# A shorter expert ring and half-size weight buffers in a two-layer decoder trunk

## The diff under test

The ring has 9 slots in place of 10. The two whole weight buffers become three buffers of half a chunk, each of which is released and loaded by itself. Chunks that are read by columns are laid out by the host so that a half holds half of the columns. The buffer for kept chunks doubles: chunks 7 and 5 of layer 0, 13 and 15 of layer 1. Four chunks in place of five are staged in the ring at the start. The total of these buffers is the same, 128 KB a partition. The diff, cut to its core:

```diff
--- before.py
+++ after.py
...
-RING = 10
+RING = 9
 GROUP = 2
...
-NWB = 2
+HALVES = 3
 L0_CHUNKS = 4 + 2 + 4
...
-KEPT = (7, 13)
+KEPT = ((7, 5), (13, 15))
...
-    streamed = 0
+    halves = 0
     for layer in range(DEPTH):
...
             for c in range(CHUNKS[layer]):
-                if c == KEPT[layer]:
-                    yield "kept", layer
-                    continue
-                n = streamed
-                streamed += 1
-                if n < NWB:
-                    yield "wbuf", n
-                elif n < NWB + STAGED:
-                    yield "ring", n - NWB
+                if c in KEPT[layer]:
+                    yield "kept", layer * len(KEPT[layer]) + KEPT[layer].index(c)
+                elif layer == b == 0 and 1 <= c <= STAGED:
+                    yield "ring", c - 1
                 else:
-                    yield "wbuf", n - STAGED
+                    yield "halves", halves
+                    halves += 2
...
         gains = sb("gains", D)
-        wbuf = sb("wbuf", NWB * CH).rearrange("p (n k c) -> p n k c", n=NWB, k=KD)
+        half_buf = sb("half_buf", HALVES * CH // 2).rearrange("p (n c) -> p n c", n=HALVES)
         ring = sb("ring", RING * 2 * D).rearrange("p (r d) -> p r d", r=RING)
-        staged = ring.rearrange("p (n r) d -> p n (r d)", r=2)
-        kept = sb("kept", CH).rearrange("p (k c) -> p k c", k=KD)
+        staged = ring[:, 0:2 * STAGED].rearrange("p (n r) d -> p n (r d)", r=2)
+        kept = sb("kept", 2 * CH).rearrange("p (n c) -> p n c", n=2)
         cst = sb("cst", C_END)
...
                             sp.wait_ge(sem("bias_loaded"), 16)
-                        if t == 0:
-                            flat = wbuf[:, 0].rearrange("p k c -> p (k c)")
-                            sp.dma_start(flat[:, 0:CH // 2], w[:, 0:CH // 2]).then_inc(sem("half_chunk_in"), 16)
-                            sp.dma_start(flat[:, CH // 2:], w[:, CH // 2:]).then_inc(sem("chunk_in0"), 16)
-                        elif kind == "ring":
+                        if kind == "ring":
                             sp.dma_start(staged[:, n], w).then_inc(sem(f"staged_in{n}"), 16)
...
                                 if layer:
-                                    sp.wait_ge(sem("kept_used"), layer * NBLK)
-                                sp.dma_start(kept.rearrange("p k c -> p (k c)"), w).then_inc(sem("kept_in"), 16)
+                                    sp.wait_ge(sem(f"kept_used{n % 2}"), layer * NBLK)
+                                sp.dma_start(kept[:, n % 2], w).then_inc(sem(f"kept_in{n % 2}"), 16)
                         else:
-                            if n >= NWB:
-                                sp.wait_ge(sem("chunks_free"), n - NWB + 1)
-                            sp.dma_start(wbuf[:, n % NWB].rearrange("p k c -> p (k c)"), w
-                                         ).then_inc(sem(f"chunk_in{n % NWB}"), 16)
+                            for part in range(2):
+                                m = n + part
+                                if m >= HALVES:
+                                    sp.wait_ge(sem("halves_free"), m - HALVES + 1)
+                                sp.dma_start(half_buf[:, m % HALVES], w[:, part * CH // 2:(part + 1) * CH // 2]
+                                             ).then_inc(sem(f"half_in{m % HALVES}"), 16)
                         t += 1
...
-                if n % GROUP == 0:
+                if n >= RING and (n - RING) % GROUP == 0 or n == RING:
                     for rows in range(2):
-                        pool.wait_ge(sem(f"pairs_summed{rows}"), n // GROUP + 1)
+                        pool.wait_ge(sem(f"pairs_summed{rows}"), (n - RING) // GROUP + 1 + AHEAD)
                 if n % TOPK == 0:
                     pool.wait_ge(sem("idx_ready"), n // TOPK + 1)
-                if n < RING and n % 2 == 0:
+                if n < 2 * STAGED and n % 2 == 0:
                     pool.wait_ge(sem("staged_free"), n // 2 + 1)
...
-            def next_chunk():
+            class Chunk:
+                def __init__(self, kind, n, by_rows):
+                    self.kind, self.n, self.by_rows, self.seen = kind, n, by_rows, -1
+                    if kind == "kept":
+                        pe.wait_ge(sem(f"kept_in{n % 2}"), 16 * (n // 2 + 1))
+                    if kind == "ring":
+                        pe.wait_ge(sem(f"staged_in{n}"), 16)
+                def half(self, part):
+                    m = self.n + part
+                    if self.kind == "halves":
+                        if part > self.seen:
+                            self.seen = part
+                            pe.wait_ge(sem(f"half_in{m % HALVES}"), 16 * (m // HALVES + 1))
+                        return half_buf[:, m % HALVES]
+                    flat = kept[:, self.n % 2] if self.kind == "kept" else staged[:, self.n]
+                    return flat[:, part * CH // 2:(part + 1) * CH // 2]
+                def __getitem__(self, key):
+                    k = key[1]
+                    if self.by_rows:
+                        return self.half(k // (KD // 2)).rearrange("p (k c) -> p k c", k=KD // 2)[:, k % (KD // 2)]
+                    part, first = divmod(key[2].start, CW // 2)
+                    return self.half(part).rearrange("p (k c) -> p k c", k=KD)[:, k, first:first + P]
+                def first_half_read(self, ins):
+                    if self.kind == "halves":
+                        ins.then_inc(sem("halves_free"), 1)
+            def next_chunk(by_rows=True):
                 kind, n = HOMES[chunks[0]]
                 chunks[0] += 1
-                if chunks[0] == 1:
-                    pe.wait_ge(sem("half_chunk_in"), 16)
-                    return wbuf[:, 0]
-                if kind == "kept":
-                    pe.wait_ge(sem("kept_in"), 16 * (n + 1))
-                    return kept
-                if kind == "ring":
-                    pe.wait_ge(sem(f"staged_in{n}"), 16)
-                    return staged[:, n].rearrange("p (k c) -> p k c", k=KD)
-                pe.wait_ge(sem(f"chunk_in{n % NWB}"), 16 * (n // NWB + 1))
-                return wbuf[:, n % NWB]
+                return Chunk(kind, n, by_rows)
...
-                kind = HOMES[chunks[0] - 1][0]
-                pe.sem_inc(sem({"ring": "staged_free", "wbuf": "chunks_free", "kept": "kept_used"}[kind]), 1)
+                kind, n = HOMES[chunks[0] - 1]
+                pe.sem_inc(sem({"ring": "staged_free", "halves": "halves_free", "kept": f"kept_used{n % 2}"}[kind]), 1)
...
                                     stop=last and k == tiles[-1])
+                    if k == KD // 2 - 1 and w is not dtw:
+                        w.first_half_read(ins)
                     if tick is not None and k % 2 and k < tiles[-1]:
...
                                         start=k == 0, stop=k == KD - 1)
+                    if j == 1 and len(tiles) > 2:
+                        w.first_half_read(ins)
                 return ins
...
                     pe.wait_ge(sem("dve_full"), jobs["dve"])
-                    pe.sem_inc(sem("staged_free"), 2)
+                    pe.sem_inc(sem("staged_free"), 1)
+                    chunk_free()
                     return
...
                                    bcT[:, (d - 4) * 4:(d - 3) * 4].rearrange("p g t -> p (g t)"), 4)
-                    w = next_chunk()
+                    w = next_chunk(by_rows=False)
                     out = fill("act")
...
                                 ins = pe.matmul(out_z, hnT[:, k], w[:, k], start=k == 0, stop=k == KD - 1)
+                                if k == KD // 2 - 1:
+                                    w.first_half_read(ins)
                     if g < SG and g % 2:
...
                     if hd % 2 == 0:
-                        w = next_chunk()
+                        w = next_chunk(by_rows=False)
                     out = fill("act")
...
                     ins.then_inc(sem("act_full"), 1)
-                    if hd % 2:
+                    if hd % 2 or w.kind == "halves":
                         chunk_used("act")
...
+def by_column_halves(chunks):
+    n = len(chunks)
+    return chunks.reshape(n, P, KD, 2, CW // 2).transpose(0, 1, 3, 2, 4).reshape(n, P, CH)
 def tiles_last(v):
...
         consts[:, C_GAIN + layer * KD:C_GAIN + (layer + 1) * KD] = tiles_last(a["attn_norm"][layer])
-    weights = [chunked(np.concatenate([q_and_k, pooled, v], axis=1)), chunked(a["even_w_out"][0]), chunked(a["peer_w_q"][0]),
-               chunked(w_in[:, SI:SI + XBC]), chunked(w_in[:, 0:SI]), chunked(a["ssm_w_out"][0]),
-               chunked(a["peer_w_q"][1])]
+    weights = [chunked(np.concatenate([q_and_k, pooled, v], axis=1)), chunked(a["even_w_out"][0]), by_column_halves(chunked(a["peer_w_q"][0])),
+               by_column_halves(chunked(w_in[:, SI:SI + XBC])), chunked(w_in[:, 0:SI]), chunked(a["ssm_w_out"][0]),
+               by_column_halves(chunked(a["peer_w_q"][1]))]
```

(9 more changed lines are left out.)

## The computation

```python
for layer in range(2):
    hn = rmsnorm(h, attn_norm[layer])
    h = h + (pool_attention_mixer if layer == 0 else ssd_mixer)(hn, ...)
    h = h + peer_ffn(rmsnorm(h, ffn_norm[layer]), w_q, sub_keys, expert_u, expert_v)

def peer_ffn(h, ...):                # for each block of n = 128 tokens
    q = x @ w_q                      # (n, 8 heads, 2, 128)
    s = q . keys                     # scores against 2 x 128 keys, top 16 of each
    idx, gate = top16_of_pair_sums(s), softmax(best)
    u = expert_u[idx]                # (n, 8, 16, 1024), gathered rows
    act = gelu(u . x)
    return sum((gate * act) * expert_v[idx])     # gathered rows again
```

## Where the time went without the edit

| | before |
|---|---|
| time, median of 3 runs (lowest to highest) | 1641.1 us (1640.09 to 1644.71) |
| the profiled execution's own time | 1642.93 us |
| its span in the profile | 1641.1 us |
| moved by DMA | 665.99 MB, mean 406 GB/s |
| busy: TensorE (PE) / VectorE (DVE) / ScalarE (ACT) | 1191.8 / 1174.9 / 522.6 us |
| GpSimd (POOL) waiting for TensorE before it issued a gather | 789.8 us |
| chain that ended last, by share | DMA 30%, PE 28%, DVE 26%, ACT 7%, issue 7%, POOL 2% |

### Profiler output for the unedited kernel

One profiled execution on the slowest core, in us unless ns is written; L12 is line 12 of the kernel. 1 busy time (PEld: TensorE's weight loads), 2 busy tenths in 40 slices (PEclk: granted clock), 3 DMA queues, 4 the chain that ended last, 5 costly groups with the idle time before them and its releaser, 6 DMA issues.

```text
span 1641.1 us, 21546 instructions
## 1 busy us (share of the span) xinstructions
PE 1191.8 (73%) x7384; PEld 579.4 (35%) x7384; DVE 1174.9 (72%) x3348; ACT 522.6 (32%) x1207; POOL 590.9 (36%) x525
## 2 busy tenths in 40 slices
PE   8876685768748885978785798599597955555555
PEld 3552232225405662432263366344134611111111
DVE  3557868776678778897665877689966577777755
ACT  0132134222223563642132256355211322222211
POOL 1043333534433223323333432232343444444451
PEclk9987898989968997998998799799798977787776
DMA  9599999999999999999999999999999999999996
GB/s 378 245 375 422 423 423 421 421 422 422 422 412 382 422 423 409 397 422 424 420 423 422 400 422 423 423 403 402 366 412 423 421 421 421 421 421 421 421 421 263
DMA packets 84076, 665.99 MB, mean 406 GB/s; under 512 B 9376, under 2 KB 9520, under 8 KB 10752
## 3 DMA queue, kind: packets, MB, share of 16 engines
q0 software_dynamic: 74608, 540.65, 79.8%
q1 hardware_dynamic: 9216, 123.46, 17.9%
q10 hardware_dynamic: 144, 0.52, 0.1%
HBM read 663.55 MB, written 1.05 MB: 405 GB/s over the span
## 4 chain that ended last, share of the span: by engine, by line
DMA 30%; PE 28%; DVE 26%; ACT 7%; issue 7%; POOL 2%; DVEq 0%; POOLq 0%; ACTq 0%; SPq 0%
DMA ring<-in_experts,idx 30%; PE acc L846 11%; DVE ring L1453 9%; PE act_bank L551 6%; PE dve_bank L537 6%; DVE scratch L1097 3%; ACT L884 2%; DVE onehot L1097 2%; POOL ring L480 2%; ACT scratch L884 2%; ACT diag L1031 1%; DVE scratch L1269 1%; PE act_bank L537 1%; ACT scratch L958 1%; PE act_bank L773 1%
## 5 line engine op out<-in xcount | busy, mean ns | idle before, releaser
L480 POOL DMA_INDIRECT ring<-in_experts,idx x512 | 584.9, 1142 | 1005.3 <-PE acc L846 789.8
L846 PE MATMUL acc<-ring,diag 64*64 64x512 f32 x4096 | 617.8, 731 | 362.3 <-ACT diag L1031 340.6
L1453 DVE CUSTOM_DVE_ANT_0 ring<-ring,hn 128x1024 f32<-128x1024 f32 x512 | 622.4, 1224 | 267.3 <-DMA ring<-in_experts,idx 247.8
L846 PEld LDWEIGHTS acc<-ring,diag 64*64 64x64 f32 x4096 | 155.6, 154 | 723.3 <-ACT diag L1031 468.1
L1024 ACT ACTIVATE acts<-dots 128x2 f32<-128x2 f32 x256 | 52.0, 203 | 720.9 <-DVE dots L1453 703.0
L551 PE MATMUL act_bank<-hnT,wbuf 128*128 128x128 f32 x1856 | 235.3, 285 | 24.9 <-ACT scratch L958 17.4
L551 PEld LDWEIGHTS act_bank<-hnT,wbuf 128*128 128x128 f32 x1856 | 221.8, 198 | 76.3 <-issue 76.3
L1031 ACT ACTIVATE diag<-cst,coefs 128x64 f32<-128x64 f32 x512 | 150.2, 340 | 226.1 <-DVE coefs L1461 191.7
L884 ACT ACT_TABLE_LOAD x80 | 102.6, 1283 | 19.2 <-DMA rowc<-in_rows 16.9
L1461 DVE TENSOR_TENSOR coefs<-acts,gate 128x2 f32<-128x2 f32 x256 | 41.3, 161 | 74.4 <-ACT acts L1024 54.7
L1024 ACT ACT_TABLE_LOAD x68 | 87.2, 1283 | 5.9 <-ACT scratch L884 0.4
(11 more groups left out here) (143 smaller groups left out, 911.2 us busy)
## 6 DMA issues: line engine op xcount, KB each, us to landing
wbuf<-in_weights SPq DMA_DIRECT2D x50, 2048.0 KB
ring<-in_weights SPq DMA_DIRECT2D x5, 2048.0 KB, 19.8
ring<-in_experts,idx POOLq DMA_INDIRECT x512
kept<-in_weights SPq DMA_DIRECT2D x2, 2048.0 KB, 23.6
wbuf<-in_weights SPq DMA_DIRECT2D x2, 1024.0 KB, 7.5
scratch<-in_bias POOLq DMA_DIRECT2D x1, 1024.0 KB, 11.5
scratch<-in_bands POOLq DMA_DIRECT2D x1, 768.0 KB, 13.4
h<-in_x SPq DMA_DIRECT2D x1, 512.0 KB, 4.2
```

Source lines behind the costliest of these rows:

```text
L480: pool.indirect_dma_start(ring[:, n % RING], None, io[f"experts{layer}"], bass.IndirectOffsetOnAxis(idx[:, at:at + 1], 0),).then_inc(sem(f ...
L846: last[rows] = pe.matmul(acc[rows][half][home:home + HALF_P], diag[part, n % DIAGS], ring[part, slot, D + half * CW:D + (half + 1) * CW], ...
L1453: dve.tensor_tensor_reduce(out=ring[:, slot, 0:D], in0=ring[:, slot, 0:D], in1=hn[:, phase % NBLK], scale=1.0, scalar=0.0, op0=ALU.mult, o ...
```

## Forecast, written ahead of the run

The prediction took DMA throughput to bound the kernel from the first gathers until the last land. From 1641.1 us it took 7.4 saved (9.9 less 2.5) and added 2 for dips: 1635.7 us, range 1627 to 1649 us.

## Measured

New time over old: 1.0036, so close to no change.

| | before | after |
|---|---|---|
| time, median of 6 runs (lowest to highest) | 1642.05 us (1640.09 to 1644.71) | 1648.69 us (1648.17 to 1651.42) |
| ratio | | 1.0036, 95% interval 1.0024 to 1.0048 |
| the profiled execution's own time / its span | 1642.93 / 1641.1 us | 1648.17 / 1646.4 us |
| moved by DMA | 665.99 MB, mean 406 GB/s | 661.81 MB, mean 402 GB/s |

A forecast was written before the change was run, and what follows sets the result against it.

The forecast's parts named there:

- Bytes are time between the first gathers and the last: First gathers to last landing: DMA throughput binds, so two skipped 2.097 MB loads save 9.9 us at 422 GB/s.
- The fear that layer 1's part would be lost: Near 1160 to 1180 us, where the bus runs dry: part of layer 1's saving may be lost, within the 2 us.
- About half a chunk of the early weights moves into the full stretch, 2.5 us back: Layer 0's early weights: 1.05 MB leaves the idle stretch at 60 to 80 us, cutting the 9.9 us saving to 7.4.
- About five dips get up to 1 us deeper or lose part of the saving: 2 us: Stretches with VectorE nearly full, such as 480 to 500 and 1160 to 1180 us: 2 us lost in all.
- a slot is held for about four gather times of 2.5 us: Ring: dot, gelu, diagonal and matmuls hold a slot that long, so nine slots keep the bus full in the last phase.
- The shallower weight buffers, taken together with the slot: Ring and weight buffers: 1 MB each less can be under way; both counted in the 2 us for dips.
- the late weights: TensorE: waits for late weight halves, some 3 us in all, hold back the sums that free slots.
- the forecast's other side: Five dips cost 2.5 us each (12.5 us) plus 3 us of late weights: 1649 us; chance of slower 0.22.
- The low end of the range: Whole kernel: 1627 us, the fastest time in the predicted range; chance of faster 0.51.

## Afterwards

### Why the prediction was wrong

The forecast was 1635.7 us, 0.33% faster; measured were 1648.69 us, 0.36% slower. The main cause is the ring of nine slots in place of ten: that part alone, in the kernel before, cost 9.7 us (ratio 1.0059, interval 1.0043 to 1.0076). The three half buffers alone cost 6.1 us (1.0037). The skipped loads gave 11.3 us back (8 to 15), measured by loading them again. The sum, 9.7 + 6.1 - 11.3 = 4.5 us, agrees with the measured 5.9 us (0.0036 x 1642) within the intervals. Point by point:

- **Bytes are time between the first gathers and the last.** Right. With the two skipped loads put back the changed kernel took 1661.16 us, 11.3 us more by ratios, where the forecast had 2 x 2.097 MB at 422 GB/s = 9.9 us. The fear that layer 1's part would be lost in a stretch that isn't full did not come true: the loads put back left the missing bus time (what the share of the 16 DMA engines lacks to full between the first gather and the last) at 24.0 us (23.4 without them). The Trainium skill, "DMA: Bandwidth & Descriptors", section "Bandwidth", has 425 GB/s for a load of 16 MB; full stretches of this kernel show 420 to 424.
- **About half a chunk of the early weights moves into the full stretch, 2.5 us back.** Right. With the half buffers alone 0.93 MB more fell after 86 us, 2.2 us; after the whole change 3.23 MB less fell there, 7.7 us, and the forecast said 7.4.
- **About five dips get up to 1 us deeper or lose part of the saving: 2 us.** This is the step that failed. Nine slots alone cost 9.7 us, with 8.2 us more of bus time missing. The argument was that a slot is held for about four gather times of 2.5 us, taken from the chain dot, gelu, diagonal, matmuls. That holds for the last phase, where the share stayed at 1.02. It leaves out the blocks of side work that VectorE puts between a pair's dots and its coefficients. One such block of 9 us at about 635 us stops GpSimd's gathers for 12.4 us in the kernel before and for 15.6 us in the kernel before with small packets, both with ten slots, and for 14.9 us with nine slots alone. The stop was there all along. With ten slots two gathers still had to land when it ended, with nine only one, and in 646 to 656 us the DMA share was 0.99 and 0.94 with ten slots and 0.67 with nine. The second mistake of the step was to count only dips that already showed: at 270 to 280 us the share was 1.02 before and 0.78 with nine slots alone, and about half of that kernel's loss arose by 330 us. With ten slots three or four gathers had still to land whenever the next was issued there, with nine one or two, after the same stop of 7 us.
- **The shallower weight buffers, taken together with the slot.** They showed less: with the three half buffers alone 2.1 us more of bus time were missing. TensorE waited for a half chunk only once in the trace after, 2.1 us, about as before (1.7 us), so the late weights of the forecast's other side (3 us) were not there. That other side, 1649 us, hit the time in part by luck: it had 12.5 us for the slot and the buffers in the dips (9.7 and 2.1 measured), 3 us of late weights that did not come, and no term for packets. The low end of the range, 1627 us, is worked out from no term; with every loss at nothing the forecast's terms give 1641.1 - 9.9 = 1631.2 us.
- **A term that the sum did not have: smaller packets.** Half a chunk is 8 KB a partition, a whole one 16 KB. With nothing changed but the streamed weights in 8 KB packets the kernel took a ratio of 1.0013 (1.0002 to 1.0025), 2.1 us. Two 8 KB packets took 629.2 ns and one of 16 KB 618.5 ns (618.5 to 622.5 in the traces with 16 KB packets). The Trainium skill, "DMA: Bandwidth & Descriptors", section "Why small descriptors are slow (HBM only)", says that each packet carries a fixed overhead inside a DMA engine; the trace agrees in kind, with 7 to 11 ns for the packet more.

With 9.7 for the slot in place of 2, and 2.1 for the packets and 2 for the weight buffers, the forecast's own sum would have been 1641.1 - 7.4 + 9.7 + 2.1 + 2 = 1647.5 us, 1.2 us under the measured 1648.69 us.

What stays open is how much of the ring's cost hangs on the order of side work and coefficients. With coefficients and diagonals ahead of the side work the kernel with ten slots took 12.3 us more, and one slot less cost 5.3 us (1.8 to 8.7) there, which is neither clearly less than the 9.7 us (7.1 to 12.5) of the old order nor the same. That the blocks of side work make the stops is read from the timelines; no run took the blocks away. Nor was a ring of eight or eleven slots measured, so how the cost goes on with depth, and whether an odd number of slots adds to it, isn't known.

### What to carry to other kernels

In a kernel bound by DMA throughput, a buffer given away has a price that the mean DMA share doesn't show: compare the longest time in which the issuer of loads waited with the time that a load takes from issue to landing, since what was issued before the stop has to last through it. Here that time was 14.2 us (median) with nine slots against a stop of 14.9 us, and 16.1 us with ten slots and small packets against a stop of 15.6 us. That is a comparison of two traces and no proven threshold, and shorter stops in a row do it too: 7.0, 5.5 and 6.0 us within 25 us made the first notch with nine slots. The number of buffers alone doesn't tell: the stop is the time of six gathers, and nine slots didn't bridge it; a slot whose pair still waits for its sum has nothing under way. A stretch with a share of 1.0 says that the queue didn't run dry, not by how much. And when a load is split, price the packets: the same bytes in half-size packets took 1 to 2% more time of the DMA engines here.

### What the hardware showed that was not expected

The weights' packets of 8 KB a partition took 314.6 ns against 618.5 ns for 16 KB, 1.7% more a byte (1.1% against the slowest mean of 16 KB packets in another kernel's trace, 622.5 ns). It is small, but it is paid on every streamed byte. The DMA rate of full stretches doesn't prove it: it fell from 420.25 to 419.60 GB/s with these packets, but to 419.31 with nine slots and the coefficients ahead of the side work, where the packets are those of before. And a longer wait for dots and gelu came from doing the urgent work first: with the coefficients ahead of the side work, VectorE's wait for the gelu rose from 54.7 to 117.0 us and the kernel lost 12.3 us.
